# A streaming encoder step: zero-padded meta keys, and attention operands read where they lie

## The chip, the cores and the metric

The kernel runs on one core of a Trainium2 chip. The metric is the device time of one execution in microseconds; the kernel before took 2896.62 us, the median of three runs (2896.26 to 2900.8).

## What is computed

One step of a two-layer encoder over 656 rows: 16 learned meta tokens, 512 prompt rows and 8 streams of 16 new rows. Every layer normalises the rows, makes one combined projection, runs two attentions side by side, gates and adds their outputs, projects back, and ends with a convolutional feed-forward block. All numbers are float32. Of the two attentions only the part for the 512 prompt rows is touched here. It attends to 528 keys: the 16 meta tokens, then the prompt, causal by chunks of 64.

```python
# differential attention, 8 heads, two maps m of 64 dimensions, values of 128
s = einsum("bqhmd,bkhmd->bhmqk", qb, k) * 64 ** -0.5 + bias
p = softmax(where(mask, s, -inf))
out = einsum("bhqk,bkhe->bqhe", p[:, :, 0] - lam * p[:, :, 1], v)
# MLA, 8 heads, 64 + 32 dimensions, values of 64
s = (einsum("bqhn,bkhn->bhqk", qn, k_nope) + einsum("bqhe,bke->bhqk", qp, k_pe)) * 96 ** -0.5
out = einsum("bhqk,bkhe->bqhe", softmax(where(mask, s, -inf)), v)
```

## The kernel before, in words

Rows are kept transposed, with features on the 128 partitions and the 656 rows along the free dimension. The program is written engine by engine, unrolled, with semaphores between the engines, so each engine runs its own list in order. In each of the two layers come: the normalisation and the projections of the MLA latents and queries, the MLA prompt stage, the MLA part of the streams (with the first projection blocks of the differential attention woven in), the projections of keys and values, the differential part of the streams, the differential prompt stage, the gates and the output projection, and the feed-forward block. Most of the time is weight blocks of 1024x128: SP loads one, ScalarE (ACT) copies its high part (line 1160), VectorE (DVE) takes the low part (line 1594), and TensorE multiplies three ways (lines 557, 558, 561).

**The MLA prompt stage** (`mla_prompt`, defined once for TensorE, ACT and DVE). A step is one head and one block of 128 queries; the queries of block i see 16 + 128 (i + 1) keys, so a head has four steps of growing size, and `two_heads` runs the eight steps of a pair of heads. For a step TensorE makes the scores (line 637), DVE masks them and takes the maximum (1661 to 1663), ACT the exponential with its sum (1199), DVE the reciprocal and the scaling (1669, 1671), TensorE turns the result in one transpose of 16 columns for the meta keys (647) and one per 128 prompt keys (649), ACT copies them into `mla_eT` (1204 for the 16 meta rows, 1205 for the rest), TensorE multiplies with the values (660 for the 16 meta keys, 662 for each 128 prompt keys) and DVE copies the product to `obT` (1677). A float32 product here is two records in the trace. The order on TensorE in step u is: scores of step u + 2, values of step u - 1, transposes of step u. On DVE it is: the scaling of step u + 1, the copy of the values product of step u - 1, the maximum of step u + 2. On ACT: the copies of step u, the exponential of step u + 2.

The operands come from staging copies by GpSimd (POOL): `stage_heads` copies a head's queries into `mla_qs` (line 2115) and its values into `mla_vs` (2122, 2124), for two heads in turn, and TensorE waits for the semaphores `qs` and `vs` at each head's first step. The values in `mla_vs` are 64 columns of one head, so the products of lines 660 and 662 use 64 columns, at partitions 0 to 63 of the output for the first head of a pair and 64 to 127 for the second. The meta keys' product uses 16 partitions of `mla_eT` and `mla_vs`.

**The differential prompt stage** (`diff_prompt`) has the same steps, with two maps of scores of 64 partitions each (line 703), the transposes (715, 717), the copies to `d_eT` (1234, 1235), and the values product of 16 meta keys (728) and of 128 prompt keys each (730), here with 128 columns. Between these, `mix_part` weaves in the blocks of the gate and of the MLA output projection (lines 557 to 561). In each step TensorE runs: a part of a block, the transposes, the scores of step u + 2, another part, the values. ACT and DVE take the block's Tanh (`gate_b`, line 1251), its product (1739) and the splits of the next weights (1160, 1594) between their own steps. The operands are again staged by GpSimd: keys into `d_ks` (2114), queries into `d_qs` (2115), and after them the head's bias by DMA (2128). The meta values come by DMA into the 16 rows of `v_meta` (2216).

In both stages the meta tokens' value rows (`vb_meta`, `v_meta`) have 16 partitions. GpSimd also spreads the rotary key to all heads (2153) ahead of the MLA stage, builds the streams' operands, copies `v_tok` (2203) and moves the feed-forward block's state rows (2235 to 2240). A helper `late` increments a semaphore `past_wait` after a wait whose block number isn't a plain number; where the loops are unrolled it emits nothing, and GpSimd has such an increment written out in three loops.

Of the kernel before, what the change touches and what calls it, by code (L numbers as in the profile page):

```python
# [20 lines left out]
ds = bass.ds  # L21
# [72 lines left out]
def build(nc, x_prompt, x_sample, cache_a_k, cache_a_v, cache_b_ckv, cache_b_krope, state_ffn_conv,  # L94
# [6 lines left out]
    with ctx:  # L101
# [17 lines left out]
        def run(start, *what):  # L119
# [53 lines left out]
            ("vb_meta", [META, H * VB]), ("krT", [P, T]), ("ckvT", [P, KC, T]),  # L173
# [5 lines left out]
        mla_vs, = run(names["mla_eT"][1], ("mla_vs", [P, 2, QT + 1, VB]))  # L179
        assert names["mla_vs"][1] <= names["ukT"][1]  # L180
        mla_qs, = run(names["uk"][0], ("mla_qs", [P, 2, SEQ]))
# [7 lines left out]
        v_tok, kT, v_meta = run(R1, ("v_tok", [P, QT, D]), ("kT", [P, KD, T]), ("v_meta", [META, D]))  # L189
# [22 lines left out]
        ds_, d_eT, d_qs, d_bias, d_ks = run(  # L212
            ZW, ("d_s", [P, 2, 2, PM]), ("d_eT", [P, 2, QT + 1, P]), ("d_qs", [P, 2, SEQ]),
            ("d_bias", [P, 2, PM]), ("d_ks", [P, 2, PM]))
        o_stage, = run(names["d_qs"][0], ("o_stage", [P, 2, SEQ]))
# [54 lines left out]
        past_wait = sem("past_wait")  # L270
# [15 lines left out]
        for kind in ("mla", "diff"):  # L286
            att[kind] = {n: sem(f"{kind}_{n}") for n in
                         ("qs", "scores", "max", "exp", "p", "turned", "pT", "out", "out_done")}
        att["mla"]["vs"] = sem("mla_vs")
# [7 lines left out]
        stage_ready, kv_turned, tok_ready, tok_stored, k_copied, v_copied = (  # L297
            sems(n) for n in ("stage_ready", "kv_turned", "tok_ready", "tok_stored", "k_copied", "v_copied"))
# [20 lines left out]

        def late(e, *at):  # L320

            if not all(isinstance(x, int) for x in at):
                e.sem_inc(past_wait, 1)
# [36 lines left out]
        def _(e):  # L360
# [15 lines left out]
            def free(l, b, i=0):  # L376
                slot = b % 2
                e.wait_ge(w_split[slot], uses(l, slot, b // 2 + i))
                late(e, i)
                return slot  # L380
# [13 lines left out]
            for l in range(DEPTH):  # L394
# [30 lines left out]
                for i in range(0, H // 2):  # L425
# [60 lines left out]
                for j in range(2):  # L486
                    e.wait_ge(tok_stored[j], l * (48 * KD) + 48 * KD)
                    e.wait_ge(v_copied[j], l * (KD // 2) + KD // 2)
# [34 lines left out]
                for g, (f0, n) in enumerate(GROUPS):  # L523
                    for i in range(0, n):
# [16 lines left out]
        def _(e):  # L541
            mm = e.matmul

            def block_ready(l, b, i):
# [4 lines left out]
                late(e, i)  # L549
# [74 lines left out]
            def mla_prompt(l):  # L624
                a = att["mla"]

                def scores(i2, u, first=False):
# [3 lines left out]
                    if i == 0:  # L631
                        e.wait_ge(a["qs"], l * H + i2 * 2 + hh + 1)
                    e.wait_ge(a["max"], l * H * QT if first else step - 1)
                    rows = slice(0, NOPE + ROPE)
                    for c, (lo, hi) in enumerate(((0, min(n, 512)), (512, n))):
                        if lo < hi:
                            last = mm(acc[:, u % 2, c, 0:hi - lo], mla_qs[rows, hh, P * i:P * (i + 1)],
# [1670 lines left out]
```

## Time and profile before

| | before |
|---|---|
| median of three runs | 2896.62 us |
| lowest, highest | 2896.26, 2900.8 us |
| the profiled execution's own time | 2900.71 us |
| its span, first to last instruction | 2898.9 us |
| mean granted TensorE clock | 0.953 of full speed |
| busy share: TensorE, weight loads, DVE, ACT, GpSimd | 94%, 87%, 50%, 32%, 9% |
| MLA prompt stage, first and second layer (us from the span's start) | 207.86 to 296.52, 1619.47 to 1716.23 |

The engines are called PE (TensorE's products), PEld (its weight loads, which run ahead of the products), DVE, ACT and POOL (GpSimd). In a view in order of time a row has the start and the duration in us, the engine, the line, the operation with output and inputs, the shape (rows*columns of the weights, then the moving operand), the number of instructions merged into the row, and in brackets the idle time before it with what ended it. "issue" means that nothing the profile shows was waited for. Two clock levels are granted to TensorE, 1.00 (2.4 GHz) and 0.50 (1.2 GHz).

### The profile page before, as it was taken

The page shows a single profiled execution, that of the slowest core. Times are in us where ns is not written, and L with a number is a line of the kernel's source. Part 1 is how long each engine was busy: PE and PEld are TensorE (multiplying, and loading weights), DVE is VectorE, ACT ScalarE, POOL GpSimd, SP SyncE. Part 2 cuts the span into 40 slices and gives each one's busy share as a digit, 9 for nine tenths or more (in the row PEclk, how much of TensorE's full clock was granted, in tenths as well). Part 3 has the DMA queues.
Part 4 walks back from the last instruction along what each step waited for, and adds up shares of the span by engine and source line. Part 5 has one row for each costly group of instructions (what it writes and reads, how often), then busy time and mean ns, then how long its engine had stood idle before and what let it go on. Part 6 is the DMA issues. An engine that isn't in the chain of part 4 may idle for free.

```text
span 2898.9 us, 44217 instructions
## 1 busy us (share of the span) xinstructions
PE 2720.7 (94%) x17564; PEld 2510.7 (87%) x17564; DVE 1451.3 (50%) x2602; ACT 925.3 (32%) x2022; POOL 258.8 (9%) x684
## 2 busy tenths in 40 slices
PE   6899999899999999999998999998999999999997
PEld 5875889677899999999898668896778999999997
DVE  5745231355544673745657342214555456547375
ACT  3324223355511321212233332234553123222132
POOL 3100100200000110101001011002000001001010
PEclk8989999899999999999999799998999999999998
DMA  4220214511122222222223002235112222222222
GB/s 124 55 68 1 54 54 122 167 45 49 47 72 72 71 66 78 74 68 74 62 68 73 17 9 66 66 111 160 45 48 59 67 70 73 73 73 73 73 67 79
DMA packets 376863, 202.43 MB, mean 70 GB/s; under 512 B 66438, under 2 KB 368636, under 8 KB 376658
## 3 DMA queue, kind: packets, MB, share of 16 engines
q1 hardware_dynamic: 346722, 178.99, 22.2%
q10 hardware_dynamic: 25344, 12.27, 1.4%
q0 software_dynamic: 4592, 8.35, 1.0%
q8 instruction: 140, 2.29, 0.3%
q14 instruction: 65, 0.53, 0.1%
HBM read 183.84 MB, written 17.88 MB: 70 GB/s over the span
## 4 chain that ended last, share of the span: by engine, by line
PE 83%; DVE 6%; ACT 5%; issue 1%; DVEq 1%; DMA 1%; ACTq 0%; SPq 0%; POOL 0%
PE ps L557 23%; PE ps L561 22%; PE ps L558 22%; PE ps L703 1%; PE ps L662 1%; PE ps L730 1%; DVE w_lo L1594 1%; ACT w_hi L1160 1%; PE ps L608 1%; PE ps L611 1%; ACT ms L1199 1%; PE ps L728 1%; PE ps L829 1%; PE ps L660 1%; PE ps L877 1%
## 5 line engine op out<-in xcount | busy, mean ns | idle before, releaser
L557 PE MATMUL ps<-hn_hi,w_hi 128*128 128x328 f32 x2848 | 897.1, 321 | 13.2 <-DVE w_lo L1594 8.7
L558 PE MATMUL ps<-hn_lo,w_hi 128*128 128x328 f32 x2848 | 879.4, 314 | 0.0
L561 PE MATMUL ps<-hn_hi,w_lo 128*128 128x328 f32 x2848 | 664.2, 315 | 0.0
L1594 DVE TENSOR_TENSOR w_lo<-w_raw,w_hi 128x1024 fp32r<-128x1024 f32 x300 | 367.1, 1224 | 533.0 <-ACT w_hi L1160 531.1
L1160 ACT ACTIVATE w_hi<-w_raw 128x1024 fp32r<-128x1024 f32 x300 | 316.6, 1057 | 882.7 <-PE ps L561 811.3
L557 PEld LDWEIGHTS ps<-hn_hi,w_hi 128*128 128x128 f32 x2848 | 540.3, 190 | 37.0 <-issue 17.4
L558 PEld LDWEIGHTS ps<-hn_lo,w_hi 128*128 128x128 f32 x2848 | 541.1, 190 | 0.2
L561 PEld LDWEIGHTS ps<-hn_hi,w_lo 128*128 128x128 f32 x2848 | 486.8, 190 | 0.0
L557 PE MATMUL ps<-s_hi,w_hi 128*128 128x328 f32 x704 | 219.5, 318 | 15.3 <-DVE w_lo L1594 11.4
L558 PE MATMUL ps<-s_lo,w_hi 128*128 128x328 f32 x704 | 218.8, 316 | 0.0
L561 PE MATMUL ps<-s_hi,w_lo 128*128 128x328 f32 x704 | 165.4, 317 | 0.0
L2019 DVE TENSOR_TENSOR hT<-ps,hT 128x656 f32<-128x656 f32 x64 | 53.8, 841 | 205.8 <-PE ps L561 205.8
L557 PEld LDWEIGHTS ps<-s_hi,w_hi 128*128 128x128 f32 x704 | 134.3, 191 | 17.8 <-DVE w_lo L1594 13.3
L558 PEld LDWEIGHTS ps<-s_lo,w_hi 128*128 128x128 f32 x704 | 134.8, 192 | 0.0
L561 PEld LDWEIGHTS ps<-s_hi,w_lo 128*128 128x128 f32 x704 | 121.4, 191 | 0.0
L1228 ACT ACTIVATE d_s<-d_s,small 128x144 f32<-128x144 f32 (+3 forms) x128 | 72.6, 568 | 109.7 <-DVE small L1720 107.8
L2239 POOL COPY st_out<-up 128x2 f32<-128x2 f32 x88 | 37.7, 428 | 777.1 <-ACTq L1537 777.1
L2051 DVE SCALAR_TENSOR_TENSOR conv<-up,par,conv 128x672 f32<-128x672 f32 x88 | 82.5, 938 | 6.6
L2053 DVE SCALAR_TENSOR_TENSOR conv<-up,par,conv 128x672 f32<-128x672 f32 x88 | 80.9, 919 | 6.6
L558 PE MATMUL ps<-m_lo,w_hi 128*128 128x328 f32 x256 | 78.5, 312 | 0.0
L558 PE MATMUL ps<-oa_lo,w_hi 128*128 128x328 f32 x256 | 78.5, 312 | 0.0
L557 PE MATMUL ps<-m_hi,w_hi 128*128 128x328 f32 x256 | 78.5, 313 | 0.0
(346 smaller groups left out, 4094.8 us busy)
## 6 DMA issues: line engine op xcount, KB each, us to landing
w_raw<-in_w_in SPq DMA_DIRECT2D x98, 512.0 KB
w_raw<-in_w_up SPq DMA_DIRECT2D x88, 512.0 KB
w_raw<-in_w_down SPq DMA_DIRECT2D x32, 512.0 KB
out<-tok_out ACTq DMA_DIRECT2D x32, 256.0 KB, 2.4
k_past<-in_cache_a_k SPq DMA_DIRECT2D x16, 512.0 KB, 5.1
v_past<-in_cache_a_v SPq DMA_DIRECT2D x16, 512.0 KB, 4.4
w_raw<-in_w_a_br SPq DMA_DIRECT2D x16, 512.0 KB
w_raw<-in_w_out SPq DMA_DIRECT2D x16, 512.0 KB
```

The costliest lines, as they stand in the source:

```text
L557: mm(dst[:, c, :], w_hi[:, slot, k, :], x_hi[:, k, cols], start=(k == 0), stop=False)
L558: mm(dst[:, c, :], w_hi[:, slot, k, :], x_lo[:, k, cols], start=False, stop=False)
L561: last = mm(dst[:, c, :], w_lo[:, slot, k, :], x_hi[:, k, cols], start=False, stop=(k == nk - 1))
L608: mm(acc[:, slot, c, 0:HALF], w_hi[:, slot, k, :], x_hi[:, k, cols], start=(k == 0), stop=False)
L611: mm(acc[:, slot, c, 0:HALF], w_lo[:, slot, k, :], x_hi[:, k, cols], start=False, stop=False)
L1160: act(w_hi[:, slot], w_raw[:, slot], ACT.Copy).then_inc(hi_done[slot], 1)
L1228: last = act(ds_[:, u % 2, m, 0:n], ds_[:, u % 2, m, 0:n], ACT.Exp, bias=negmax[:, c:c + 1], accum_out=sums[:, c:c + 1])
L1594: tt(w_lo[:, slot], w_raw[:, slot], w_hi[:, slot].bitcast(F32), ALU.subtract).then_inc(w_split[slot], 1)
L2019: tt(h, accs(s), h, ALU.add).then_inc(acc_free[s], 1)
L2051: stt(c, up[:, x, ag, 1:1 + CW], par[:, ds(f + 2 * FT, 1)], c, ALU.mult, ALU.add)
L2053: stt(c, up[:, x, ag, 2:2 + CW], par[:, ds(f + 4 * FT, 1)], c, ALU.mult, ALU.add).then_inc(up_used[x] if ag == 0 else gconv_done, 1)
L2239: copy(sout[:, 0:2, ds(t + ag * FT, 1)].rearrange("p r o -> p (r o)"), up[:, x, ag, PM:PM + 2]).then_inc(st_saved[x], 1)
```

## The change

The meta rows of the four tiles that carry them are widened to 128 partitions, cleared, and used in full by the products. GpSimd clears `vb_meta` ahead of spreading the rotary key, and `v_meta` ahead of its DMA; DVE clears row block 0 of `mla_eT` and of `d_eT` at the start of the stage. ACT waits for GpSimd's spread before it writes `vb_meta` and `vb_tok`. TensorE reads queries from `qbT` and `qT`, keys from `kT`, and values from `vb_tok` and `vb_meta` where they lie; `mla_qs`, `mla_vs`, `d_qs` and `d_ks` and the copies into them go, with the semaphores `qs` and `vs` and the waits on them. In MLA the weights of a values product are now the columns of both heads of the pair, so that the product has 128 output partitions; DVE copies the 64 of the step's head as before, and the others aren't used. The bias DMAs of the differential stage stay on GpSimd's queue with a loop of their own, in which heads 0 and 1 go first, then the meta values, then the others. `k_copied` and `v_copied` become one semaphore each with counts to match, and `late` and `past_wait` go.

```diff
-            ("vb_meta", [META, H * VB]), ("krT", [P, T]), ("ckvT", [P, KC, T]),
+            ("vb_meta", [P, H * VB]), ("krT", [P, T]), ("ckvT", [P, KC, T]),
...
-        v_tok, kT, v_meta = run(R1, ("v_tok", [P, QT, D]), ("kT", [P, KD, T]), ("v_meta", [META, D]))
+        v_tok, kT, v_meta = run(R1, ("v_tok", [P, QT, D]), ("kT", [P, KD, T]), ("v_meta", [P, D]))
...
-                    if i == 0:
-                        e.wait_ge(a["qs"], l * H + i2 * 2 + hh + 1)
...
-                            last = mm(acc[:, u % 2, c, 0:hi - lo], mla_qs[rows, hh, P * i:P * (i + 1)],
-                                      one(kbT[rows, ds(i2 * 2 + hh, 1), lo:hi]), start=True, stop=True)
+                            last = mm(acc[:, u % 2, c, 0:hi - lo], qbT[rows, i2 * 2 + hh, META + P * i:META + P * (i + 1)],
+                                      kbT[rows, i2 * 2 + hh, lo:hi], start=True, stop=True)
...
-                    if i == 0:
-                        e.wait_ge(a["vs"], l * H + i2 * 2 + hh + 1)
...
-                    out = tq[VB * hh:VB * (hh + 1), u % 2, 0:P]
-                    mm(out, mla_vs[0:META, hh, 0, :], mla_eT[0:META, u % 2, 0, :], start=True, stop=False)
+                    out = tq[:, u % 2, 0:P]
+                    pair = slice(i2 * 2 * VB, (i2 + 1) * 2 * VB)
+                    mm(out, vb_meta[:, pair], mla_eT[:, u % 2, 0, :], start=True, stop=False)
                     for k in range(i + 1):
-                        last = mm(out, mla_vs[:, hh, 1 + k, :], mla_eT[:, u % 2, 1 + k, :], start=False, stop=(k == i))
+                        last = mm(out, vb_tok[:, k, pair], mla_eT[:, u % 2, 1 + k, :], start=False, stop=(k == i))
...
-                            last = mm(d_scores[:, at + lo:at + hi], d_qs[rows, hh, P * i:P * (i + 1)],
-                                      d_ks[rows, hh, lo:hi], start=True, stop=True)
+                            last = mm(d_scores[:, at + lo:at + hi], qT[rows, i2 * 2 + hh, META + P * i:META + P * (i + 1)],
+                                      kT[rows, i2 * 2 + hh, lo:hi], start=True, stop=True)
...
-                    mm(d_out, d_eT[0:META, u % 2, 0, :], v_meta[:, ds(h * P, P)], start=True, stop=False)
+                    mm(d_out, d_eT[:, u % 2, 0, :], v_meta[:, ds(h * P, P)], start=True, stop=False)
...
-                    e.wait_ge(a["qs"], l * H + t + 1)
                     act(halves(one(mixed_b[:, ds(t, 1), :])), d_acc, ACT.Tanh, scale=0.5).then_inc(acc_free[B_MB % 2], 1)
...
+                e.wait_ge(kr_spread, l + 1)
                 for t in range(QT + 1):
                     e.wait_ge(vb_mm, l * (QT + 1) + t + 1)
-                    dst = vb_meta[:] if t == 0 else vb_tok[:, t - 1, :]
+                    dst = vb_meta[0:META, :] if t == 0 else vb_tok[:, t - 1, :]
...
+                e.memset(mla_eT[:, :, 0, :], 0.0)
...
+                e.memset(d_eT[:, :, 0, :], 0.0)
...
+                e.memset(vb_meta[:], 0.0)
+                e.drain()
                 for h in range(H):
                     last = copy(kbT[64:96, h, :], krT[64:96, 0:PM])
-                last.then_inc(kr_spread, 1)
-                e.drain()
-                e.wait_ge(qb_done, l * H + H)
-                e.wait_ge(kb_mm, l * (H // 2) + H // 2)
-                stage_heads("mla", l, slice(0, NOPE + ROPE), qbT, mla_qs, False)
+                e.drain().then_inc(kr_spread, 1)
...
-                stage_heads("diff", l, slice(0, P), qT, d_qs, True, meta_values)
+                def bias(h):
+                    e.wait_ge(att["diff"]["max"], l * (H * QT) + max(h - 1, 0) * QT)
+                    e.dma_start(d_bias[:, h % 2, :], toeplitz[h]).then_inc(bias_loaded[h % 2], 16)
+
+                bias(0)
+                bias(1)
...
+                e.memset(v_meta[:], 0.0)
+                e.drain()
+                e.dma_start(v_meta[0:META, :], a_v_prompt[l, 0, 0:META].rearrange("t h e -> t (h e)")).then_inc(v_meta_loaded, 16)
+                for h in range(2, H):
+                    bias(h)
```

## Rows read from the trace of the kernel before

**Rows 1.** The page, part 4: the chain that ended last, by engine:

```profile
PE 83%; DVE 6%; ACT 5%; issue 1%; DVEq 1%; DMA 1%; ACTq 0%; SPq 0%; POOL 0%
```

**Rows 2.** PEld in order of time, MLA at full clock: start, us, operation, [idle]:

```profile
255.66 0.19 PEld L660 LDWEIGHTS ps<-mla_eT,mla_vs 16*64 16x64 f32 x2 [0.80 <-ACT mla_eT L1205]
256.01 0.85 PEld L662 LDWEIGHTS ps<-mla_eT,mla_vs 128*64 128x64 f32 x8 [0.17 <-issue]
257.03 0.09 PEld L647 LDWEIGHTS tp<-consts,ms 128*16 128x16 f32 x1 [0.17 <-issue]
```

**Rows 3.** PEld in order of time, MLA of the second layer at half clock:

```profile
1625.87 0.28 PEld L660 LDWEIGHTS ps<-mla_eT,mla_vs 16*64 16x64 f32 x2
1626.48 0.29 PEld L662 LDWEIGHTS ps<-mla_eT,mla_vs 128*64 128x64 f32 x2 [0.33 <-issue]
1627.10 0.09 PEld L647 LDWEIGHTS tp<-consts,ms 128*16 128x16 f32 x1 [0.33 <-DVE ms L1671]
...
1641.62 0.28 PEld L660 LDWEIGHTS ps<-mla_eT,mla_vs 16*64 16x64 f32 x2
```

**Rows 4.** PEld in order of time, differential stage, a head's third and fourth steps:

```profile
640.79 0.29 PEld L728 LDWEIGHTS ps<-v_meta,d_eT 16*128 16x128 f32 x2 [0.20 <-issue]
...
644.06 0.30 PEld L703 LDWEIGHTS ps<-d_ks,d_qs 64*128 64x128 f32 x4 [0.71 <-DVE small L1720]
...
646.29 0.29 PEld L728 LDWEIGHTS ps<-v_meta,d_eT 16*128 16x128 f32 x2 [0.67 <-ACT d_eT L1235]
646.71 0.97 PEld L730 LDWEIGHTS ps<-v_tok,d_eT 128*128 128x128 f32 x8
647.59 0.19 PEld L557 LDWEIGHTS ps<-hn_hi,w_hi 128*128 128x128 f32 x1
```

**Rows 5.** DVE in order of time, MLA:

```profile
214.38 0.85 DVE L1671 TENSOR_SCALAR ms<-ms,small 128x400 f32<-128x400 f32 x1
...
247.51 0.28 DVE L1677 COPY obT<-ps 64x128 f32<-64x128 f32 x1 [0.37 <-PE ps L662]
...
257.14 0.29 DVE L1677 COPY obT<-ps 64x128 f32<-64x128 f32 x1 [0.94 <-PE ps L662]
...
259.95 0.43 DVE L1671 TENSOR_SCALAR ms<-ms,small 128x400 f32<-128x400 f32 x1
```

**Rows 6.** ACT in order of time, MLA and differential stage:

```profile
262.19 0.25 ACT L1204 ACTIVATE mla_eT<-tp 16x128 f32<-16x128 f32 x1
...
636.88 0.72 ACT L1251 ACTIVATE mixed_b<-ps 128x656 f32<-128x656 f32 x1 [2.15 <-PE ps L561]
...
640.50 1.04 ACT L1160 ACTIVATE w_hi<-w_raw 128x1024 fp32r<-128x1024 f32 x1
```

**Rows 7.** Busy time by stretch of MLA: us, PE, PEld, DVE, ACT, POOL, PEclk, DMA:

```profile
207.86:225.20 17.34, 16.45 (x49) 9.50 (x50) 7.63 (x31) 7.25 (x21) 2.12 (x5) 0.50 0.00 1
225.20:296.52 71.32, 62.44 (x368) 40.05 (x368) 39.81 (x161) 33.91 (x110) 6.79 (x17) 0.98 0.00 1
1619.47:1651.30 31.83, 30.80 (x99) 19.04 (x100) 13.64 (x53) 11.08 (x34) 3.35 (x8) 0.50 0.00 1
1651.30:1716.23 64.93, 56.98 (x318) 36.20 (x316) 34.21 (x140) 30.18 (x97) 5.56 (x14) 0.92 0.00 1
```

**Rows 8.** DVE in order of time, differential stage:

```profile
641.58 1.23 DVE L1594 TENSOR_TENSOR w_lo<-w_raw,w_hi 128x1024 fp32r<-128x1024 f32 x1 [0.98 <-ACT w_hi L1160]
```

**Rows 9.** Tile mla_vs: ns min/median/max, first and last start, forms:

```profile
L662 PEld LDWEIGHTS ps<-mla_eT,mla_vs x320: 132/137/230, 214.9 to 1715.3; 128*64 128x64 f32 x160
```

**Rows 10.** Groups by line on GpSimd: busy us, mean ns, idle and its releasers:

```profile
L2115 POOL COPY mla_qs<-qbT 96x512 f32<-96x512 f32 x16 | 9.7, 607 | 137.4 <-PE ps L819 120.9 <-PE ps L637 16.2 <-issue 0.3
...
L2184 POOL MEMSET pdT<- 128x512 f32 x2 | 1.1, 528 | 0.0
```

**Rows 11.** Tile v_meta: ns min/median/max, first and last start, forms:

```profile
L728 PE MATMUL ps<-v_meta,d_eT x128: 270/306/372, 585.8 to 2183.4; 16*128 16x128 f32 x128
...
L2216 POOL DMA_DIRECT2D v_meta<-out x2: 507/514/520, 571.2 to 2000.4; - x2
```

## What the change was predicted to do

> **What bounds the kernel now.** I read the page first: the chain that ended last lies on TensorE for 83% of the span [rows 1], and where a chain runs over another engine it is a short hand-over. So what counts is the time that TensorE stands, or is made to stand, inside the two prompt attention stages that the diff touches, twice each (two layers). Then I read TensorE's weight loads (PEld) in order of time there, because a pause between two loads that no other engine causes is marked "issue".
>
> In the MLA stage every values step shows the same thing. The two records of the 16-row, 64-column meta product start 0.35 us ahead of the next load, and a pause of 0.17 with releaser "issue" stands before that load; after the last 64-column load there is another 0.17 before the transpose's load, which is 128 rows deep [rows 2]. The eight loads between follow each other at 0.85/8 = 0.106 us. So the pair should take 0.21 and takes 0.35 (0.14 lost), and eight records should take 0.85 and take 1.02 (0.17 lost, I count 0.16 with the spread of the steps). In the stretch at half clock the same two pauses are 0.33 [rows 3]; there records stand twice 0.106 apart, so that the pair costs 0.61 instead of 0.43 (0.18 lost) and the two that follow 0.62 instead of 0.43 (0.19 lost).
>
> In the differential stage only the meta product is small, 16 rows deep with all 128 columns: a pause of 0.20 before it, and 0.42 to the next load where two records take 0.22 (the eight behind it: 0.88/8 = 0.11 each), so 0.20 lost behind it [rows 4]. Loads of 128 rows and 128 columns follow the streamed products with no such pause. I read the pauses as the price of changing the shape of the array's used part, since they stand only where it changes.
>
> **The change part by part.** *Meta keys padded, both heads' values at once.* All loads of a values step become 128 by 128, like their neighbours. That removes both pauses in either stage. How much reaches the end depends on what runs beside it.
>
> MLA at full clock: one head takes 257.14 - 247.51 = 9.63 us, and once in a head DVE stands idle on the values product of the head's last step, 0.37 us at the end of a pair's first head and 0.94 at the end of its second [rows 5]. Outside this point the head goes through DVE and ACT in turn: ACT starts the copy of the transposed weights straight behind the exponential, with no idle before it [rows 6], and TensorE waits 0.80 for it [rows 2]. So only the gaps between that release and the product's end count: 0.14 + 0.16 in the third step, 0.14 in the fourth, 0.44 a head, of which DVE can use 0.37 where that is its whole idle time. I take 0.37 for both kinds of head; past that point DVE and ACT, handing over to each other, are what is late next. The stretch at half clock is 17.34 + 31.83 = 49.2 us at the two starts, with TensorE busy 16.45 and 30.80 of it [rows 7], so it is bound by TensorE; a head takes 1641.62 - 1625.87 = 15.75 there [rows 3], so 3.1 heads run in it, and all four steps count: 4 x 0.37 = 1.5 each, 4.7 us. The other 12.9 heads give 12.9 x 0.37 = 4.8. MLA: 9.5 us.
>
> Differential stage: each step has 0.20 + 0.20. In the last step of a head TensorE waits twice, for DVE before the scores (0.71, of which 0.17 is a pause of its own) and for ACT before the meta product (0.67) [rows 4]. That release comes from a chain that starts when a gate block ends in the head's second step: ACT's Tanh at 636.88, its split at 640.50 [rows 6], DVE's split at 641.58 behind it [rows 8], the maxima, the scores at 644.06. This chain has no TensorE work in it, so what TensorE saves between the block's end and 646.29 turns into more waiting. Left on the path are 0.20 behind the fourth step's meta product and 0.20 + 0.20 in the first step: 0.6 a head. 16 heads: 9.6 us. The upper end, if every pause counted: 64 x 0.40 = 25.6, and in MLA 51.6 x 0.30 + 4.7 = 20.2.
>
> *Wider weights.* A 64-column load lasts 137 ns, and the 128-column one 0.19 us [rows 4, 9]. Behind a running product that isn't seen: the loads stand 0.106 apart at 64 columns and 0.11 at 128 [rows 2, 4], so I count nothing (448 x 0.004 = 1.8 us if all of it were on the path; it is why I took 0.37 and not 0.41). The Trainium skill (TensorE: Matmul & The Clock Gate, section LDWEIGHTS (loading the stationary operand)) says that a load's time goes with its columns at 1.2 columns per ns; by that the 64 more columns would cost 53 ns, an estimate from the page, and with every one of the 448 loads exposed the sum would be a loss of 5 us instead of a gain of 19. The row agrees on the size of one load and not on its being exposed.
>
> *GpSimd's copies go.* The MLA queries' copy stands idle 120.9 us over the two layers until TensorE has done the key products, and no row has TensorE wait for it; a copy lasts 607 ns [rows 10]. What could be won is DVE's speed beside it: one TENSOR_SCALAR of 128x400 lasted 0.85 where another copy was running and 0.43 where none was [rows 5]. Elsewhere DVE's instructions last the same beside a copy as without one, so I count 0, with 0.4 to 1 for the range. The Trainium skill (Advanced Engine Details and Errata, section VectorE Performance Modes) says that the second port of VectorE is shared with GpSimd, so that the two block each other; by that the gain would be larger, as priced among the rivals.
>
> *New zeroing.* DVE clears two 128-element rows of the turned weights at the start of each stage: four instructions of 256 elements a partition that the trace doesn't show. The ends are nothing and 0.53 us, GpSimd's fill of 128x512 [rows 10]; I take 0.3, near a half of that for half the elements. It lies where DVE waits for the first scores, and would cost 1.2 us in all without that cover. GpSimd's clear of the MLA meta values is some 0.53 and stands in front of the rope copies; ACT now waits for these before it writes the values, but GpSimd's next work after them sat idle 60 us a layer [rows 10], so nothing. The clear of the other meta values is 2 x 0.53 = 1.1 in front of their DMA, issued at 571.2 and first used at 585.8 [rows 11]: hidden. On GpSimd's queue the first two bias DMAs go out one and two pairs of copies, some 1.2 and 2.4 us, earlier; they may then collide with the last stream's loads, 0 to 1 us a layer; I take 0. Later bias DMAs wait for the same maxima as before. ACT's wait for staged queries ahead of the Tanh goes, but TensorE was what came last there [rows 6]. The merged semaphores count the same events; the removed increments were GpSimd's, which idles.
>
> **Sum.** 9.5 + 9.6 = 19 us. The profiled execution took 2900.7 (span 2898.9), 4.1 above the median of the three runs, 2896.6; against the median: 2877.
>
> **The rivals.** *More of it counts.* Either the chains over ACT and DVE shorten too, then up to 25.6 + 20.2 = 46 us, 2851; or TensorE's clock rises sooner. It stands at its lower level of 1.2 GHz in both MLA starts, after the 64-row products ahead, and dips later: 49.2 + 71.32 x 0.02/0.5 + 64.93 x 0.08/0.5 = 62 us [rows 7]. Half clock costs 1 - 9.63/15.75 = 0.39 of that, 24 us. Fuller, closer products may end it sooner: 19 - 3 + 24 = 40, 2857 (the 3 is what the same pauses no longer save at half clock). Or DVE gains beside GpSimd after all: 64 of the larger copies at 0.85 - 0.43 = 0.42 are 27 us, if each stood in DVE's way on the path [rows 5]. For it: the pauses are idle time, and fewer of them leave a denser engine. Against: nothing in the rows ties the rise to the product's shape, and one DVE instruction in the MLA stages shows the delay, not 64. Chance 0.22.
>
> *It doesn't do what it says.* The pauses belong to the accumulation's start or to a wait that has no releaser, and stay with 128 rows: 2895 to 2897. For: they are marked "issue", not drain. Against: they stand at the meta product in both stages, and where the columns are 128 only on the rows' account. Chance 0.10.
>
> *Wide loads are exposed (slower).* Place: the MLA values steps, where the accumulating products are short. Price: 0.19 - 0.137 = 0.053 for each of 320 + 128 = 448 loads [rows 4, 9], 24 us, so 2896.6 - 19 + 24 = 2902. It decides from 19/448 = 0.042 a load on. For: each product is only 128 columns long. Against: the differential stage runs just such loads at 0.11. The Trainium skill's rule on load times (the page and section named above), taken without any overlap, would come to the same. Chance 0.04; with a clock that stays down 19/0.39 = 49 us longer, which would cancel the gain too, 0.08.
>
> **How the numbers follow.** Forecast 0.60, more 0.22, nothing 0.10, slower 0.08. No change means within 0.2%, 5.8 us, about what a measurement of this kernel can tell. Faster 0.82, same 0.10, slower 0.08. The range leaves out some of the largest gains and the two last cases: 2853 to 2891. The forecast's own bounds are 2870 to 2885.
>
> **What would show it.** Right: in the MLA values steps loads of 128x128 follow with no "issue" pause, pair to next 0.21 to 0.22; a head of MLA near 9.25; TensorE's waits for ACT longer than 0.80; the two waits of the differential stage's fourth step longer than 0.71 and 0.67 by what the steps before saved; GpSimd without its 64 larger copies. Wrong: pauses still there, loads over 0.15 apart, or a stage at the lower clock for longer than 17 and 32 us.

## The result, and the profile after

The changed kernel took 2855.76 us (median of 4 runs, 2852.45 to 2860.41) against 2896.84 for the kernel before beside it: 0.9852 of its time, 95% interval 0.9832 to 0.9871, a gain of 41 us. A later batch gave 2862.3 against 2896.01, 0.9885 (0.9865 to 0.9904). The forecast was 2877, a gain of some 20. The sign was right, the size was off by a factor of two; the time lies inside the stated range because that took in the rival "More of it counts", not by the forecast's own sum.

The chain that ended last still lies on TensorE, 81% where it was 83% [rows 1]; the page's parts 1 and 4 of the kernel after (busy time and share of each engine, then that chain by engine):

```profile
PE 2664.0 (93%) x17564; PEld 2494.2 (87%) x17564; DVE 1447.2 (51%) x2606; ACT 922.9 (32%) x2022; POOL 223.3 (8%) x608
...
PE 81%; DVE 6%; ACT 6%; DMA 2%; issue 2%; DVEq 2%; ACTq 0%; SPq 0%; POOL 0%
```

The pauses. PEld of the kernel after in order of time, a values step of MLA at full clock (as [rows 2]) and two fourth steps of the differential stage (as [rows 4]); L645 is the MLA meta product, L647 its values, L633 the first turn, L711 and L713 the differential ones:

```profile
228.54 0.30 PEld L645 LDWEIGHTS ps<-mla_eT,vb_meta 128*128 128x128 f32 x2 [0.80 <-ACT mla_eT L1186]
228.76 0.97 PEld L647 LDWEIGHTS ps<-mla_eT,vb_tok 128*128 128x128 f32 x8
229.65 0.09 PEld L633 LDWEIGHTS tp<-consts,ms 128*16 128x16 f32 x1
...
616.69 0.30 PEld L711 LDWEIGHTS ps<-v_meta,d_eT 128*128 128x128 f32 x2 [0.67 <-ACT d_eT L1216]
616.91 0.97 PEld L713 LDWEIGHTS ps<-v_tok,d_eT 128*128 128x128 f32 x8
...
636.01 0.30 PEld L686 LDWEIGHTS ps<-kT,qT 64*128 64x128 f32 x4 [0.98 <-DVE small L1693]
638.24 0.30 PEld L711 LDWEIGHTS ps<-v_meta,d_eT 128*128 128x128 f32 x2 [0.67 <-ACT d_eT L1216]
```

No "issue" pause stands in a values step. The pair is 0.22 ahead of the next load (0.35 before), and the eight loads take 0.89/8 = 0.111 us each. A head of the differential stage takes 638.24 - 616.69 = 21.55; the same head took 22.16 before. That is 0.61 less, where 0.6 was forecast.

The clock. Busy time by stretch of MLA of the kernel after (as [rows 7]: us, PE, PEld, DVE, ACT, POOL, PEclk, DMA):

```profile
205.29:215.20 9.91, 9.02 (x26) 5.85 (x27) 4.76 (x20) 4.59 (x12) 0.00 (x0) 0.50 0.01 2
215.20:286.90 71.70, 60.44 (x392) 45.66 (x391) 41.73 (x173) 36.43 (x119) 0.00 (x0) 1.00 0.00 1
1606.44:1614.70 8.26, 7.51 (x21) 4.70 (x21) 3.89 (x17) 3.50 (x10) 0.00 (x0) 0.50 0.00 0
1614.70:1687.80 73.10, 61.28 (x397) 46.28 (x396) 42.71 (x176) 37.53 (x121) 0.00 (x0) 1.00 0.01 1
```

The granted clock is back at its upper level after 9.91 and 8.26 us where it took 17.34 and 31.83, and the dips that followed (0.98 and 0.92 in the long stretches [rows 7]) are gone in this execution (1.00). The two stages together are 185.42 - 162.97 = 22.5 us shorter; 9.5 was forecast.

At full clock a pair of heads now takes 248.93 - 229.96 = 18.97. DVE of the kernel after in order of time, two ends of a pair (as [rows 5]):

```profile
229.96 0.29 DVE L1649 COPY obT<-ps 64x128 f32<-64x128 f32 x1 [0.71 <-PE ps L647]
...
248.93 0.29 DVE L1649 COPY obT<-ps 64x128 f32<-64x128 f32 x1 [0.72 <-PE ps L647]
```

Before, heads of 9.63 and 9.91 alternated, 19.54 a pair. The gain is 0.57/2 = 0.285 a head, against the 0.37 assumed.

The new zeroing, by the views of three tiles of the kernel after (ns min/median/max, first and last start). Tile mla_eT:

```profile
L1664 DVE MEMSET mla_eT<- x2: 272/272/272, 205.2 to 1606.4; 128x256 f32 x2
```

The MLA meta values, vb_meta:

```profile
L2087 POOL MEMSET vb_meta<- x2: 526/526/526, 115.2 to 1517.8; 128x512 f32 x2
```

The differential ones, v_meta:

```profile
L2152 POOL MEMSET v_meta<- x2: 951/951/951, 566.5 to 1961.5; 128x1024 f32 x2
```

0.27, 0.53 and 0.95 us, where 0.3, 0.53 and 1.1 were taken.

### The profile page after: what moved, and what is told of

The parts are those of the page before. It is cut to its first block, busy times and chain, and to the rows that moved or that the text cites. A ratio compares the mean times of both kernels' runs of the same rounds, so it can differ in the third digit from the quotient of the medians.

```text
span 2855.8 us, 43967 instructions
## 1 busy us (share of the span) xinstructions
PE 2664.0 (93%) x17564; PEld 2494.2 (87%) x17564; DVE 1447.2 (51%) x2606; ACT 922.9 (32%) x2022; POOL 223.3 (8%) x608
## 4 chain that ended last, share of the span: by engine, by line
PE 81%; DVE 6%; ACT 6%; DMA 2%; issue 2%; DVEq 2%; ACTq 0%; SPq 0%; POOL 0%
PE ps L545 23%; PE ps L549 22%; PE ps L546 22%; PE ps L686 1%; DVE w_lo L1567 1%; ACT ms L1180 1%; ACT w_hi L1142 1%; PE ps L596 1%; DMA v_mn<-out 1%; PE ps L599 1%; PE ps L713 1%; PE ps L812 1%; PE ps L647 1%; PE ps L861 1%; PE ps L822 1%
```

## The experiments

Each time below is a mean over all runs of that kernel, beside the mean granted clock of the same runs. "Half clock" is 2 x (1 - clock) x span, the time that the whole program spends at the lower level. Kernels are named by what MLA's meta product reads and what pauses a values step has.

| kernel | MLA meta product, value columns | pause per MLA step, us | runs | us | clock | half clock, us |
|---|---|---|---|---|---|---|
| before | 16 rows, 64 | 0.14 + 0.16 | 55 | 2897.3 | 0.9551 | 260 |
| in-place reads alone | 16, 64 | as before | 12 | 2895.7 | 0.9547 | 262 |
| differential padded | 16, 64 | as before | 6 | 2882.1 | 0.9555 | 256 |
| MLA padded | 128, 128 | none | 6 | 2873.9 | 0.9618 | 219 |
| columns only | 16, 128 | 0.19 behind meta | 10 | 2885.9 | 0.9553 | 258 |
| rows only | 128, 64 | 0.17 ahead of turns | 4 | 2862.1 | 0.9615 | 220 |
| two drains | 128, 128 | 0.38 ahead of turns, more ahead of meta | 9 | 2886.0 | 0.9608 | 226 |
| one drain | 128, 128 | 0.34 behind meta | 6 | 2879.3 | 0.9602 | 229 |
| 64 rows, both stages | 64, 128 | 0.20 behind meta | 8 | 2882.4 | 0.9605 | 228 |
| no MLA meta product | none, 128 | none | 4 | 2864.2 | 0.9590 | 235 |
| after | 128, 128 | none | 9 | 2858.7 | 0.9633 | 210 |

One execution differs from the next by up to some 50 us of half clock (before: clocks of 0.950 to 0.959), so means are compared, not single profiles. The standard error of the half-clock column is 2 to 9 us, 1.8 for before and 5.1 for after. The experiments ran in four batches, each on a chip of its own, with the kernel before in every batch; it had 264, 261, 251 and 266 us of half clock there. So some 10 us between kernels of different batches can be the batch's. In the first are in-place reads alone, differential padded, MLA padded and two drains; in the second rows only and columns only; in the third one drain, 64 rows and five of after's nine runs; in the fourth the kernel without MLA's meta product. After's other four runs were made ahead of these batches. Of the last two experiments below, the first belongs to the second batch, the other to the third.

**The parts of the change.** Three kernels, each with one part undone or alone. In-place reads alone:

```diff
-out = tq[:, u % 2, 0:P]; pair = slice(i2 * 2 * VB, (i2 + 1) * 2 * VB)
+out = tq[VB * hh:VB * (hh + 1), u % 2, 0:P]
+pair = slice((i2 * 2 + hh) * VB, (i2 * 2 + hh + 1) * VB)
-mm(out, vb_meta[:, pair], mla_eT[:, u % 2, 0, :], ...)
+mm(out, vb_meta[0:META, pair], mla_eT[0:META, u % 2, 0, :], ...)
-mm(d_out, d_eT[:, u % 2, 0, :], v_meta[:, ds(h * P, P)], ...)
+mm(d_out, d_eT[0:META, u % 2, 0, :], v_meta[0:META, ds(h * P, P)], ...)
```

> The in-place reads alone: the meta products of both stages keep their 16 rows, the MLA values their 64 columns of one head. Theory (the gain is all the padding's, by pauses and by the clock that comes back sooner): the time of before, 2894 to 2899 us, with the pauses between 16-row and 128-row loads in the trace and the half-clock stretches of the MLA stage at their old lengths, about 17 us in layer 0 and 32 us in layer 1. Rival (the unforecast half of the gain, some 21 us, is the removed GpSimd copies and their semaphores): about 2876 us.

Measured: 2894.92 us, 0.9989 (0.9973 to 1.0005) of before. The removal of GpSimd's copies and of their semaphores gives nothing that can be told from no change. The rival is out. Its layer-2 MLA stage in two stretches:

```profile
1612.20:1646.00 33.80, 31.73 (x129) 19.32 (x130) 16.07 (x66) 13.90 (x43) 0.00 (x0) 0.68 0.00 1
1646.00:1704.90 58.90, 51.37 (x289) 33.10 (x287) 31.13 (x128) 27.35 (x87) 0.00 (x0) 0.92 0.01 1
```

The same with the differential stage padded (the first five lines of the edit above):

> MLA's value products as before (16 meta rows, 64 columns), differential stage padded, reads in place. Theory: the differential stage keeps its 9.6 us and MLA loses all of its gain of 22 us and what the streams behind it gained by the clock: 2885 to 2890 us. Rival (the earlier clock comes from the removed copies or from how the work lies in time, not from these products): the MLA stage is short of only its pauses, 16 heads x 0.285 = 5 us, so about 2861 to 2866 us.

Measured: 2881.69 us, 0.9937 (0.9915 to 0.9959). That is 13.6 us of mean time below the in-place reads alone, with the clock where it was: the differential stage's 9.6 us, and 4 more that lie within the errors. The traces give the stage itself more closely: from its first to its last meta load it takes 169.4 to 169.9 us in each layer wherever the meta product has 16 or 64 rows, and 165.0 to 165.2 us with 128 (164.7 with the one copy of the last experiment), all at clock 1.00. That is some 9 us in the two layers. The clock's part is MLA's.

And with MLA padded, the differential meta product at 16 rows (the last two lines of the edit):

> Differential meta products with their 16 rows, MLA padded, reads in place. Theory: only the 16 heads x 0.60 us of the differential stage come back: 2855.8 + 9.6 = 2865 us, the MLA stages staying at 81 us each. Rival (the clock's gain elsewhere hangs on the differential stage's padding too): 2872 us or more.

Measured: 2871.02 us, 0.9909 (0.9887 to 0.9931). 15 us above after, somewhat more than the 9.6, with 219 us of half clock against 210, a difference within the errors. So nearly all of the clock's gain comes with MLA's padding. PEld in order of time shows the pause back in the differential stage:

```profile
609.22 0.29 PEld L711 LDWEIGHTS ps<-v_meta,d_eT 16*128 16x128 f32 x2 [0.20 <-issue]
614.71 0.29 PEld L711 LDWEIGHTS ps<-v_meta,d_eT 16*128 16x128 f32 x2 [0.67 <-ACT d_eT L1216]
```

**What in the padding moves the clock: the pauses or the rows?** Two drains bring pauses back with every product full:

```diff
+e.drain()
 mm(out, vb_meta[:, pair], mla_eT[:, u % 2, 0, :], ...)
...
 last.then_inc(a["out"], 1)
+e.drain()
```

> After, with two drains of TensorE's queue per MLA step, one ahead of the meta product and one behind the last value product, so that pauses return while every product keeps 128 rows and 128 columns. Theory A (pauses are what held the clock down): half clock in the MLA stage returns to 17 and 32 us, time 2880 us or more. Theory B (fuller products are what raised it): half clock in MLA stays near 8 us a layer, and the time rises by the drains' own price alone, 64 steps x 2 x at most 0.15 us = up to 19 us, so 2856 to 2875 us.

Measured: 2885.23 us, 0.9954 (0.9936 to 0.9971), mean clock 0.9608. PEld in order of time and layer-2 MLA in two stretches:

```profile
242.31 0.75 PEld L648 LDWEIGHTS ps<-mla_eT,vb_tok 128*128 128x128 f32 x6
243.44 0.09 PEld L633 LDWEIGHTS tp<-consts,ms 128*16 128x16 f32 x1 [0.38 <-issue]
```

```profile
1613.70:1648.00 34.30, 30.04 (x119) 20.48 (x120) 15.15 (x63) 12.99 (x40) 0.00 (x0) 0.67 0.00 1
1648.00:1710.40 62.40, 49.09 (x299) 35.28 (x297) 32.24 (x131) 29.20 (x91) 0.00 (x0) 1.00 0.00 1
```

Both theories missed by half. The opening is slow again (0.67, as with the in-place reads alone), so the opening goes with the pauses; the rest of the stage stays at 1.00, and the whole program has 226 us of half clock, not 260. The drains' own price was above the bound: at 0.39 us for each us of half clock (the prediction's figure, from rows 3 and 5) the 16 us more of half clock would be 6 of the 27 us that the kernel lost against after. Beside "MLA padded", of its own batch, it has only 7 us more half clock, within the errors.

Rows and columns apart. Rows only (64 columns of one head in all value products):

```diff
-out = tq[:, u % 2, 0:P]; pair = slice(i2 * 2 * VB, (i2 + 1) * 2 * VB)
+out = tq[VB * hh:VB * (hh + 1), u % 2, 0:P]
+pair = slice((i2 * 2 + hh) * VB, (i2 * 2 + hh + 1) * VB)
```

> MLA's meta product padded to 128 rows, but all MLA value products with 64 columns of one head; the differential stage padded. If the pauses come from the change of rows: none is left ahead of the value loads and the turns, and with the pauses theory of the clock the half-clock stretch at the start of the MLA stages is as short as after (20 and 17 us), time 2855 to 2862 us. If they come from the change of columns too: a pause of about 0.2 us per step stays, and the time is that of the run with MLA's values as before, about 2880 us.

Columns only (16 meta rows, both heads' columns):

```diff
-mm(out, vb_meta[:, pair], mla_eT[:, u % 2, 0, :], ...)
+mm(out, vb_meta[0:META, pair], mla_eT[0:META, u % 2, 0, :], ...)
```

> MLA's meta product with its 16 rows, all MLA value products with 128 columns of two heads; the differential stage padded. If the rows make the pauses: about 0.2 us ahead of the meta's 128-row successor returns once per step, while the step to the turns (128 columns each) has none; the time lies between after and MLA's values as before, 2862 to 2875 us. If fuller columns are what keeps the clock up: the later half-clock stretches of MLA in layer 1 (3 and 10 us in before) stay away; if not, they return.

Measured: rows only 2862.5 us, 0.9888 (0.9844 to 0.9933); columns only 2885.53, 0.9965 (0.9948 to 0.9982). PEld in order of time, rows only:

```profile
246.67 0.19 PEld L645 LDWEIGHTS ps<-mla_eT,vb_meta 128*64 128x64 f32 x2 [0.80 <-ACT mla_eT L1186]
246.83 0.90 PEld L647 LDWEIGHTS ps<-mla_eT,vb_tok 128*64 128x64 f32 x8
247.90 0.09 PEld L633 LDWEIGHTS tp<-consts,ms 128*16 128x16 f32 x1 [0.17 <-issue]
```

Columns only, the same view, and layer-2 MLA in two stretches:

```profile
241.53 0.29 PEld L645 LDWEIGHTS ps<-mla_eT,vb_meta 16*128 16x128 f32 x2 [0.80 <-ACT mla_eT L1186]
241.94 0.97 PEld L647 LDWEIGHTS ps<-mla_eT,vb_tok 128*128 128x128 f32 x8
242.83 0.09 PEld L633 LDWEIGHTS tp<-consts,ms 128*16 128x16 f32 x1
```

```profile
1615.90:1650.00 34.10, 31.96 (x127) 22.19 (x127) 15.77 (x65) 13.85 (x43) 0.00 (x0) 0.68 0.00 1
1650.00:1708.50 58.50, 50.94 (x291) 37.57 (x289) 31.45 (x129) 27.27 (x87) 0.00 (x0) 0.95 0.00 1
```

So each of the two pauses in MLA has its own cause: the change of rows makes the one behind the meta product (0.41 to the next load instead of 0.22), the change of columns the one ahead of the turns. The rows are what pays. With rows alone padded the kernel is as fast as after within the errors, although the 0.17 ahead of the turns stays; at full clock a pair of heads takes 248.01 - 229.05 = 18.96 us, as after:

```profile
229.05 0.29 DVE L1649 COPY obT<-ps 64x128 f32<-64x128 f32 x1 [0.67 <-PE ps L647]
...
248.01 0.29 DVE L1649 COPY obT<-ps 64x128 f32<-64x128 f32 x1 [0.67 <-PE ps L647]
```

DVE stands idle on the value products for 11.7 us in the whole run, as after (11.8). With the columns alone padded that idle time is 29.8 us and the clock stays at 0.9553.

One drain, at the place of that pause, with the meta product's rows full:

```diff
 mm(out, vb_meta[:, pair], mla_eT[:, u % 2, 0, :], ...)
+e.drain()
```

> After, with one drain of TensorE's queue per MLA step, between the meta product and the value products: the pause of the run with 16 rows and 128 columns (0.19 us at that place), but every product with 128 rows. If the pause is what holds the clock down: its time, 2885 us, at a mean clock of 0.955. If the rows of the meta product are: mean clock 0.961 or more, and the pause's own price alone, at most 64 x 0.19 = 12 us, so 2856 to 2868 us.

Measured: 2879.86 us, 0.9948 (0.993 to 0.9967), clock 0.9602. The drain made a longer pause than 16 rows do; PEld in order of time:

```profile
244.29 0.30 PEld L645 LDWEIGHTS ps<-mla_eT,vb_meta 128*128 128x128 f32 x2 [0.80 <-ACT mla_eT L1187]
244.85 0.97 PEld L648 LDWEIGHTS ps<-mla_eT,vb_tok 128*128 128x128 f32 x8 [0.27 <-issue]
```

0.56 - 0.22 = 0.34 us, 22 us if all 64 lay on the path. It lost 18.4 us of mean time against after's five runs of the same batch (2860.8 us, 215 us of half clock), 14 x 0.39 = 5 of them by the clock, a difference of two standard errors. In its layer-2 MLA stage the opening was slow (0.73) and a later dip stood too (0.94 in the rest). A cleaner pair is the next, which has the 16-row pause of 0.20 behind the meta product at 64 rows:

```diff
-mm(out, vb_meta[:, pair], mla_eT[:, u % 2, 0, :], ...)
+mm(out, vb_meta[0:64, pair], mla_eT[0:64, u % 2, 0, :], ...)
-mm(d_out, d_eT[:, u % 2, 0, :], v_meta[:, ds(h * P, P)], ...)
+mm(d_out, d_eT[0:64, u % 2, 0, :], v_meta[0:64, ds(h * P, P)], ...)
```

> After, with the meta products of both stages reading 64 rows of the zero-padded tiles instead of 128. If the load pauses wherever neighbours differ in how many rows they use: 0.2 us per step and change returns in both stages, as with 16 rows, 2875 to 2895 us. If 64 rows are as good as 128 (the scores' 96 rows next to 128 show no pause): 2851 to 2861 us.

Measured: 2882.08 us, 0.9956 (0.9938 to 0.9973), clock 0.9605. PEld in order of time, MLA and differential stage, and layer-2 MLA in two stretches:

```profile
243.02 0.29 PEld L645 LDWEIGHTS ps<-mla_eT,vb_meta 64*128 64x128 f32 x2 [0.80 <-ACT mla_eT L1186]
243.44 0.97 PEld L647 LDWEIGHTS ps<-mla_eT,vb_tok 128*128 128x128 f32 x8
...
625.79 0.29 PEld L711 LDWEIGHTS ps<-v_meta,d_eT 64*128 64x128 f32 x2 [0.20 <-issue]
626.21 0.30 PEld L713 LDWEIGHTS ps<-v_tok,d_eT 128*128 128x128 f32 x2
```

```profile
1613.10:1647.00 33.90, 31.99 (x125) 22.05 (x125) 15.30 (x64) 13.64 (x43) 0.00 (x0) 0.67 0.00 1
1647.00:1703.80 56.80, 48.80 (x291) 35.94 (x291) 31.80 (x130) 27.48 (x88) 0.00 (x0) 1.00 0.01 1
```

Padding to 64 rows keeps the pauses: 0.42 to the next load in either stage. Beside "columns only" it has the same pause in MLA, a slower differential stage, and yet 30 us less half clock (228 against 258). Some 10 of the 30 can be the batch's (before: 251 against 261); the other 20, about twice their error, go with the rows of the meta product at an equal pause.

MLA's meta product left out:

```diff
-mm(out, vb_meta[:, pair], mla_eT[:, u % 2, 0, :], start=True, stop=False)
-last = mm(out, vb_tok[:, k, pair], mla_eT[:, u % 2, 1 + k, :], start=False, ...)
+last = mm(out, vb_tok[:, k, pair], mla_eT[:, u % 2, 1 + k, :], start=(k == 0), ...)
```

> After without MLA's meta product: its 64 products are left out, so the output lacks the meta keys' share of MLA's prompt values. No thin product, no pause, and a little less work. If pauses and 16-row products are what held the clock down: the mean clock is that of after, 0.962 to 0.967, the MLA stages' opening half-clock stretch 17 to 20 us, and the time is after's less at most 64 x 0.22 = 14 us, 2845 to 2860 us. If the padded product's own work is what raises the clock: it falls back towards 0.960 or less, and the time rises in spite of the work left out, 2865 us or more.

Measured: 2863.19 us, 0.9878 (0.9862 to 0.9895), clock 0.9590. Layer-2 MLA in two stretches:

```profile
1604.40:1638.00 33.60, 28.41 (x147) 19.36 (x148) 19.89 (x86) 16.97 (x55) 0.00 (x0) 0.89 0.01 1
1638.00:1685.90 47.90, 37.27 (x207) 27.10 (x205) 26.36 (x109) 22.95 (x75) 0.00 (x0) 0.91 0.00 1
```

and of the kernel after:

```profile
1606.40:1640.00 33.60, 29.45 (x162) 21.23 (x163) 19.00 (x82) 16.97 (x53) 0.00 (x0) 0.88 0.00 1
1640.00:1687.80 47.80, 39.34 (x256) 29.74 (x255) 27.63 (x112) 24.06 (x77) 0.00 (x0) 1.00 0.01 2
```

Neither theory is right alone. Without pauses the opening is as short as after (0.89), but the later dips are back (0.91 instead of 1.00), and the stage is no shorter for the work left out (81.5 and 81.4 us). The dips account for some 3 us of that (8 us more half clock in the stage, x 0.39); that the rest is hidden behind DVE and ACT was not tested. The lower mean clock by itself proves little, since before was at 0.9541 in this batch too.

**Half clock inside the MLA stages.** The granted clock of all 14 profiled executions settles what the mixed batches leave open. "Opening" is the time at the lower level from a stage's first scores until the clock rises, "later" what the stage has of it after that; there are two stages, one per layer, in every execution.

| MLA meta product and pauses | kernels profiled | opening, us | later, us | together, both layers, mean of the executions |
|---|---|---|---|---|
| 16 rows, with pauses | before, in-place reads alone, differential padded, columns only | 17 to 33 | 3 to 10 in 7 of 8 stages | 63 |
| 64 or 128 rows, with pauses | 64 rows, one drain, two drains | 16 to 23 | 7 in 1 of 6 | 40 |
| 128 rows, no pause at it (rows only keeps the one ahead of the turns) | MLA padded, rows only, after (twice), the two kernels of the next experiments | 7 to 13 | 3 in 2 of 12 | 21 |
| left out, no pause | no MLA meta product | 10 and 8 | 6 and 9 | 33 |

The openings of two kernels of one batch, two drains and then MLA padded (as [rows 7]):

```profile
205.74:223.05 17.31, 15.51 (x47) 10.47 (x48) 7.09 (x30) 6.32 (x19) 0.00 (x0) 0.50 0.00 1
1613.79:1636.16 22.37, 20.24 (x62) 13.51 (x63) 8.81 (x37) 7.73 (x23) 0.00 (x0) 0.50 0.00 1
...
204.33:211.85 7.52, 6.77 (x17) 3.95 (x18) 3.61 (x16) 3.44 (x9) 0.00 (x0) 0.50 0.00 0
1609.53:1618.14 8.61, 7.86 (x21) 4.72 (x21) 4.19 (x18) 3.86 (x11) 0.00 (x0) 0.50 0.00 0
```

Each of the 14 stages with a pause at the meta product opens longer than each of the 14 without, on whichever chip, and whether a change of rows or a drain makes the pause. At such pauses, 64 or 128 rows take the later dips away in all stages but one, and the longest openings (33 us) stand only with 16 rows. So both count, about 20 us of half clock each, which is 8 us of time each at 0.39.

**Can the clock be kept from falling ahead of MLA?** It falls in the absorbed-query products, whose ukT and qbT have 64 rows; they got zero rows up to 96:

```diff
-("ukT", [NOPE, H, KV_LORA])
+("ukT", [P, H, KV_LORA])
+e.memset(ukT[64:96], 0.0)
+e.wait_ge(qb_done, l * H + H)
-mm(tq[...], ukT[:, h, k * P:(k + 1) * P], qbT[0:NOPE, h, NEW:T], ...)
+mm(tq[...], ukT[0:96, h, k * P:(k + 1) * P], qbT[0:96, h, NEW:T], ...)
```

(and the 16-column product behind it in the same way)

> After, with the absorbed-query products ahead of the MLA stage (64 rows of ukT and qbT) padded with zero rows to 96, as the scores have. The clock falls in them in every run so far, at about 195 and 1600 us. If products that fill half the rows are what lets it fall: it stays up there, some 20 and 17 us of half clock go, 37 x 0.40 = 15 us, so about 2841 us. If the fall comes from the slack ahead of them (TensorE 57% busy in 180 to 185 us): half clock stays, and the time is that of after within 5 us, 2851 to 2861 us.

Measured: 2855.75 us, 0.9864 (0.9827 to 0.9902): no gain over after. The clock of 190 to 220 us was 0.89 against 0.66 after, but that of 1590 to 1620 stayed at 0.66 (0.72 after); one profile each, so no more follows. The expectation's "57% busy in 180 to 185 us" is misread; in the kernel after TensorE is busy all through these 5 us, so the rival had no slack there to go by:

```profile
180.00:185.00 5.00, 5.00 (x20) 2.75 (x18) 1.42 (x2) 1.21 (x2) 0.00 (x0) 1.00 0.60 151
```

**One copy for all turned tiles.** The zero rows allow the meta turn to be 128 columns wide, and then ScalarE needs one copy a step, in both stages:

```diff
-mm(tpt[0][0:META, 0, :], p[:, 0:META], ident, ...)
+mm(tpt[0][:, 0, :], p[:, 0:P], ident, ...)
-act(mla_eT[0:META, u % 2, 0, :], tpt[0][0:META, 0, :], ACT.Copy)
-act(mla_eT[:, u % 2, 1:2 + i, :], tpt[0][:, 1:2 + i, :], ACT.Copy)
+act(mla_eT[:, u % 2, 0:2 + i, :], tpt[0][:, 0:2 + i, :], ACT.Copy)
```

> After, with the meta turn made 128 columns wide (its extra rows meet the zero rows of the padded values), so that ScalarE empties all turned tiles of a step in one copy instead of two, in both stages. The value products wait for that copy in 42 us of the MLA stages, and two copies start 0.17 us apart where 128 more columns of one cost 0.10 us: 0.07 us x 64 steps = 4.5 us in MLA, nothing or as much again in the differential stage, so 2847 to 2852 us. Rival (the wait is set by VectorE's chain instead): 2855 us as after, or a little more for the wider turn.

Measured: 2861.6 us, 0.9878 (0.9857 to 0.9899), beside 2862.3 for after in the same batch. TensorE's wait for that copy in MLA went from 42.3 to 40.6 us only, by the group of its meta loads:

```profile
L645 PEld LDWEIGHTS ps<-mla_eT,vb_meta 128*128 128x128 f32 x128 | 20.2, 199 | 40.6 <-ACT mla_eT L1185 40.6
```

The unaltered kernel after, run as the control of that batch:

> The changed kernel again, unaltered, as the control of this batch: 2850 to 2861 us, mean granted clock 0.963 to 0.967.

Its median was just above that, at 2862.3; the clock of its five runs had a mean of 0.9624. Nothing tried beats the changed kernel by more than a measurement can tell.

## Why the prediction was right and wrong

- **The pauses, right.** They were read as the price of a change in the array's used part. Every run agrees: 16 and 64 rows pause beside 128, 64 columns pause beside 128, and 128 by 128 does not. "It doesn't do what it says" is out.
- **Differential stage, right.** 0.61 a head against 0.6, and some 9 us of the 9.6 by the length of the stage in all traces. Of the two waits that should grow, the one for DVE did (0.98 from 0.71); the one for ACT stayed at 0.67.
- **MLA at full clock, somewhat large.** 0.285 a head instead of 0.37, 16 x 0.285 = 4.6 us. The pause ahead of the turns isn't on the path, as "rows only" shows; I had counted it in the third step. The 0.37 was also read at the first head behind a dip of the clock (0.50 from 242.3 to 245.7 us); the next end of this kind, at full clock, shows 0.18:

  ```profile
  267.05 0.28 DVE L1677 COPY obT<-ps 64x128 f32<-64x128 f32 x1 [0.18 <-PE ps L662]
  ```

  TensorE's wait for ACT ahead of the meta product, which was to grow beyond 0.80, stayed at 0.80.
- **MLA at half clock, the step that failed.** The working "so 3.1 heads run in it" took the 49.2 us of half clock as given and let the pauses save 4.7 us inside it. The stretch itself shrank to 9.91 + 8.26 = 18.2. By the windows, half clock in MLA went from 62 to 18 us; 44 x 0.39 = 17 us. With 4.6 for the pauses that is some 22 of the 22.5 us measured. The sum's MLA term was 9.5; it held nothing for a clock that comes back sooner.
- **The rest of the program.** Over all runs half clock fell from 260 to 210 us, 50 x 0.39 = 19.5 us of the 38.6 by which the mean times differ; by the table of the MLA stages some 42 of the 50 lie there (63 to 21). The other 19 are the differential stage's 9.6, MLA's 4.6, and 5 that the runs don't place (in-place reads 1.6 within their error). In the two executions first profiled the clock's part was larger, 0.953 against 0.966; some of their 43 us of span is that.
- **The rival "More of it counts".** Its second mechanism, "TensorE's clock rises sooner", priced at 2857, is what happened. Its "nothing in the rows ties the rise to the product's shape" was the reason for the low chance, and it was true of the rows of one kernel: only a kernel with other products could show it. Its first mechanism, chains over ACT and DVE that shorten too, is out: outside the clock the stages gained 4.6 and some 9 us. Its third, DVE gaining beside GpSimd, is out by the in-place reads alone. There the prediction had misread the trace: not one but three of the 64 scalings of line 1671 lasted 0.85 us (at 214.38, 1625.98 and 1641.74), and even so the copies' removal gave nothing.
- **"Wide loads are exposed", out.** 0.111 apart behind a running product. One load lasts 192 ns where one of 64 columns lasted 137 [rows 9]. The Trainium skill (TensorE: Matmul & The Clock Gate, section LDWEIGHTS (loading the stationary operand)) gives 1.2 columns per ns, by which 64 more take 53 ns, an estimate. The trace agrees with 55, of which 0.111 - 0.106 = 0.005 us shows in the spacing of the loads.
- **Zeroing and moved work, right** at next to nothing.

What is shown: padding the rows of MLA's meta product raises the clock, by the means over runs inside one batch (220 us of half clock with rows only against 258 with columns only; 219 with MLA padded against 262 with the in-place reads alone). That pauses move it with the rows held full is not clear by the means of one batch (215 to 229 with one drain, 219 to 226 with two), but it is in the MLA stages of all profiles, where pauses go with the long opening and thin or missing meta products with the later dips. What stays open is why the chip grants the clock so, and why the clock in other stages differs from run to run.

## What to carry to other kernels

Where a small product stands between full ones, pad it with zero rows to the full 128, not to 64, and look at the pause on both sides of it in the order of loads. Where a stage begins at the lower clock, don't treat the length of that stretch as fixed: price it as a rival of its own with the chance of a likely case, since pauses and thin products in the stage itself decided here when it ended. Judge a gain that comes by the clock on means over many runs, beside the kernel before in the same batch, or on the stage's own granted clock in several profiles.

## What the runs showed of the hardware that was not expected

- A product padded with zero rows, which adds nothing to the result, shortened the program by more than its pauses: with a pause at that product in either case, 64 or 128 rows instead of 16 went with 40 instead of 63 us of half clock in the two MLA stages (three and four profiles), and with no pause it was 21 (six).
- Leaving that product out altogether was no faster than padding it: 0.9878 of before's time, against 0.9852 and 0.9885, with the later dips back in both MLA stages.
- A change of columns pauses the loads like a change of rows (0.17 to 0.20 us at full clock), and a drain of TensorE's queue between two full products adds 0.34 us to the step between their loads.
- Executions of one and the same kernel differ by more than 20 us with the granted clock: before ran from 2886.29 us at 0.958 to 2909.38 at 0.951 within one batch.
